# A top-4-of-32 mixture of experts on one core: chunks of 32 rows in four column tiles, results summed in PSUM

## The chip, the cores and the metric

One core of a Trainium2 chip runs the whole kernel in one launch. The metric is the device time in microseconds (us), lower is better. The core has TensorE (PE, matmuls, with PEld for its weight loads), VectorE (DVE), ScalarE (ACT), GpSimd (POOL) and SyncE (SP, which only issues transfers here), an on-chip memory of 128 partitions (`arena` in the program), eight PSUM banks of 128 x 512 floats in which matmuls accumulate, and 16 DMA engines. All data are float32.

## The reference

One layer of a decoder for 256 prompt tokens and 32 sample tokens (8 sequences of 4). A token mixer (sparse attention and a gated recurrence) comes first. The second half is the mixture of experts, cut here to what matters:

```python
def moe_ffn(h, w_router, b_router, w_up, b_up, w_down, b_down):
    xt = h.reshape(-1, D)                                  # 288 tokens, D = 1024
    top_v, top_i = lax.top_k(xt @ w_router + b_router, 4)
    wts = jax.nn.softmax(top_v, axis=-1)
    gate_dense = sum over the four choices of one_hot(top_i, 32) * wts
    for e in range(32):
        z = xt @ w_up[e] + b_up[e]                         # 1024 x 2048
        gate = jnp.minimum(z[:, :1024], 7.0)
        up = jnp.clip(z[:, 1024:], -7.0, 7.0)
        act = (up + 1.0) * gate * jax.nn.sigmoid(1.702 * gate)
        out = out + gate_dense[:, e:e + 1] * (act @ w_down[e] + b_down[e])
# then y = y + g2 * rms_norm(out, norm_ffn_post)
```

The kernel computes each expert only for the tokens that chose it. There are 4 x 288 = 1152 choices. For the given inputs the experts get, in order, 4, 32, 31, 65, 36, 41, 45, 31, 37, 33, 26, 29, 41, 99, 58, 48, 41, 41, 45, 22, 24, 26, 22, 39, 18, 38, 56, 24, 20, 37, 13 and 30 tokens.

## The kernel before

**Weights.** An expert's weights are 12 MB: four pieces of `w_up` (256 input rows each) and two of `w_down` (512 rows each), 2048 KB a piece, 192 pieces in all. SP loads them into a ring of ten places (`R_` = 10), in order (`load_piece`, L702). The first ten are requested during the end of the mixer; the last two of these wait for other work, piece 9 for the copy of x to memory. From then on piece n is requested when piece n - 10 has been used for the last time, that is by the last chunk of its expert: SP waits for `piece_used`, which TensorE counts up 12 times a chunk.

**Chunks.** The router ranks the choices of each expert on the chip and writes a table (`tab`) of the first and last chunk of each; the engines' loops run over it. A chunk is up to 64 (`SLOT`) rows of one expert. With 64 rows, experts 3 and 13 have two chunks and all others one: 34 chunks. For each chunk TensorE does, in this order:

- `slot_rows`: small matmuls that give each slot the row of memory where its result goes (L1438);
- the bias (L1450) and the up products (L1460): 32 calls of 128 x 64 weights (the tokens) and 512 columns moving (the expert's weights). The two halves of the output columns lie in two column tiles of 64, so all 128 partitions of a bank are used. Each call is two matmul instructions;
- `dispatch` of the next chunk: its 64 tokens' rows are picked out of `h2r` by a product with a 0/1 matrix (`oneslot`, made by VectorE) (L1417);
- four transposes of the activation (L1470), for which VectorE clamps gate and up and multiplies (L2447 to L2454) and ScalarE takes the sigmoid (L1849, with a table load ahead of it);
- `chunk_T`, four transposes of the next chunk's rows (L1423);
- the down products (L1487), 16 calls of 512 columns.

ScalarE then copies the result from PSUM (`yc`, L1859). GpSimd stores it by an indirect DMA to a table `slots` in memory, one row for each choice (L2544), one chunk behind.

**The end.** The last chunk isn't stored: its rows are weighted by a product. The other results are gathered from `slots` by token (L736, L738), weighted and added up by VectorE (L2475, L2477), the down biases are added by a product with the dense weights (L1504), then come the squares, the root, the gate, the residual x (from `xd` in memory) and the stores.

Of the kernel before, what the change touches and what calls it, by code (L numbers as in the profile page):

```python
# [16 lines left out]
F32 = mybir.dt.float32  # L17
I32 = mybir.dt.int32
U32 = mybir.dt.uint32
# [5 lines left out]
P = 128  # L25
# [23 lines left out]
SLOT = 64  # L49
CMAX = E + (TOPK * (TP + NS) - E) // SLOT  # L50
NCHUNK = CMAX + 1
EMPTY = 8192.0
NRES = TOPK * (TP + NS)
# [19 lines left out]
def const_table():  # L73
# [10 lines left out]

    _put("dest", 2 * 4 * (P * (np.arange(12)[None, :] // 4) + p[:, None])
         + 2 * (np.arange(12)[None, :] % 4) - EMPTY)
# [38 lines left out]
    "pe_step": ('idx_ps', 'sct_ps', 'peT_ps', 'prow_ps', 'pconst_ps', 'modT_ps', 'comp_ps', 'sq_ps', 'own_ps', 'score_ps', 'own_part', 'own_pre', 'imp_ps', 'own_comp', 'cpart', 'cfin', 'cnt_ps', 'base_ps', 'wT_ps', 'sum0', 'sum1', 'comb_ps'),  # L125
    "act_step": ('silu_c', 'comp_a', 'sg_gate', 'hf_sig', 'own_parts', 'own_a', 'lb', 'gl', 'last_yc', 'wT'),
    "dve_step": ('zeroed', 'pt_f', 'idx', 'sct', 'peT', 'prow', 'pconst', 'affine', 'comp_v', 'sq', 'own_T', 'imp', 'own_v', 'mod_w', 'lb_d', 'f', 'hk', 's_free', 's_kq', 'vm', 'onS', 'ccol', 'nch', 'tab', 'val', 'wdiag', 'diag', 'ow'),
# [127 lines left out]
def build(nc, A, O):  # L255

    with ExitStack() as ctx:
        arena_w = 53200
        arena = ctx.enter_context(nc.sbuf_tensor("arena", [P, arena_w], F32))
        banks = [ctx.enter_context(nc.psum_tensor(f"bank{i}", [P, 512], F32)) for i in range(8)]  # L260
# [49 lines left out]
        rowu = take(12).bitcast(U32)  # L310
        empty = take(P)[:, 0:1]
        take(NB * NPG - NS - 12)
# [31 lines left out]
        wst = tiny(1)  # L344
# [58 lines left out]

        slots = internal("slots", (NRES + NCHUNK, D))
        results = slots[0:NRES].rearrange("r (v c) -> (r v) c", v=2)
# [105 lines left out]
        gt, up, aT, yc, xr, sg = (view(low + 512 * i, 512) for i in range(6))  # L511

        up_fours = up.rearrange("p (t v) -> p v t", v=4)
        xr_pairs = xr.rearrange("p (m t v) -> p m v t", m=2, v=2)
        in_chunk = [view(low + 12 * NCHUNK * i, 12 * NCHUNK, 12, NCHUNK) for i in range(2)]
        spare = low + 6 * 512
        fr["at"] = spare + 2 * 2 * D
        xcT = ftake(512, KD, SLOT)
        bias = ftake(512)
        oneslot = ftake(3 * SLOT, 3, SLOT)  # L520
        slot_of = ftake(3 * NCHUNK, 3, NCHUNK)
        wdiag = ftake(NS)
        dense = ftake(3 * E, 3, E)
# [7 lines left out]
        end_at = ring_at + 2 * 4 * D  # L531
        assert not {n % R_ for n in range(PIECES - 6, PIECES)} & {2, 3, 4, 5}
        assert places[2] == end_at and places[3] == end_at + 4 * D and places[5] == places[4] + 4 * D
        gath = view(end_at, 8 * D, 8, D)
        gath_s = view(places[4], D)
        xl = view(places[4] + D, 3 * D, 3, D)
        gate_last = view(places[4] + 4 * D, 2 * D, 2, D)
        bdown = view(places[4] + 6 * D, 512)
        onr = view(scr_at, 3 * 4 * E, 3, 4, E)
        val_at = CONSTS["chunk0"][0] + NCHUNK  # L540
        val = view(val_at, 3 * E, 3, E)
        assert val_at + 3 * E <= x_at - 2 * D
        dense4 = view(scr_at, 3 * P, 3, 4, E)
        ow = view(scr_at + 4 * P, 3 * 2 * SLOT, 3, 2, SLOT)
        owT = view(routed, 3 * P)
        wT = view(routed + 3 * P, 3 * P)
        zeros = view(routed, 512)
        assert routed + 6 * P <= scr_at and scr_at + 4 * P + 6 * SLOT <= ring_at
        scr_end = view(low, D)
        accr = view(n_t, 2 * D, 2, D)  # L550
# [18 lines left out]
        def _(sp):  # L569
# [123 lines left out]
            def load_piece(n):  # L693

                e, q = n // 6, n % 6
                if q < 4:
                    src = w_up[e, 2 * P * q:2 * P * (q + 1)].rearrange("(p k) n -> p k n", k=2)
                    dst = ring[n % R_].rearrange("p (k n) -> p k n", k=2)
                else:
                    src = w_down[e, 4 * P * (q - 4):4 * P * (q - 3)].rearrange("(p k) n -> p k n", k=4)  # L700
                    dst = ring[n % R_].rearrange("p (k n) -> p k n", k=4)
                sp.dma_start(dst, src).then_inc(S(f"ld_piece{n % R_}"), 16)  # L702

            sp.wait_ge(S("mT"), KD)
            for n in range(R_):
                if n == 6:
                    sp.wait_ge(S("out_ps"), 5)
                    sp.wait_ge(S("h2"), 1)
                    for r in range(4):
                        sp.dma_start(bias[32 * r:32 * r + E], A["b_up"][0][:, 512 * r:512 * r + 512]).then_inc(S("ld_bias"), 16)  # L710
# [10 lines left out]
            for n in range(R_, PIECES):  # L721
# [3 lines left out]
                sp.wait_ge(S("piece_used"), until * 12 + 2 * (q + 1))  # L725
                load_piece(n)

            until = sp.value_load(tab[0:1, 3 * E - 2:3 * E - 1], min_val=0, max_val=CMAX - 1)
            last_chunk = sp.value_load(tab[0:1, 3 * E - 1:3 * E], min_val=E - 1, max_val=CMAX - 1)
            sp.wait_ge(S("piece_used"), until * 12 + 12)  # L730
            for q in range(4):
                sp.dma_start(bdown[32 * q:32 * q + E], A["b_down"][0][:, 512 * (q % 2):512 * (q % 2) + 512]).then_inc(S("ld_bdown"), 16)
            sp.wait_ge(S("st_yc"), last_chunk * 32 + 16)
            by_token = slots[0:NRES].rearrange("(t k) d -> t k d", k=TOPK)
            for i in range(2):
                sp.dma_start(gath[:, 4 * i:4 * i + 4], by_token[P * i:P * i + P]).then_inc(S(f"ld_gath{i}"), 16)  # L736
            for k in range(TOPK):
# [1840 lines left out]
```

## Time and profile before

| what | us |
|---|---|
| median of 3 runs | 1501.06 (1496.23 to 1505.27) |
| the profiled execution's own time | 1502.18 |
| its span in the profile | 1500.3 |
| TensorE matmuls busy | 1391.5 (93%) |
| TensorE weight loads, beside them | 616.0 (41%) |
| VectorE busy | 372.8 (25%) |
| ScalarE busy | 298.0 (20%) |
| GpSimd busy | 80.3 (5%) |
| mean DMA rate over the span | 342 GB/s |

The mixer fills the first 520 us, the experts most of the rest. "Busy" is the time in which at least one instruction of an engine was running; a duration includes the latency of the pipeline, so many short instructions in flight together have a busy time far below the sum of their durations.

### The profile page before, as it was taken

To read this page: it belongs to the slowest core of one execution; us is meant where nothing else is said; L and a number is where in the kernel's file an instruction comes from. 1 tells how busy PE (TensorE), PEld (TensorE's weight loads), DVE (VectorE), ACT (ScalarE), POOL (GpSimd) and SP (SyncE) were. 2 spreads that over 40 slices of the span, in tenths; PEclk is the share of its full clock that TensorE was granted. 3 is DMA by queue.
4 is the path that set the end of the run, shared out by engine and by line. 5 is a ranking of instruction groups with operands and counts; after the bars stand their busy time and mean duration, and the time that the engine had idled before them with its cause. 6 is when DMAs were issued, how large, how long until landed. Compare 5 with 4: busy or idle time off the path is not lost.

```text
span 1500.3 us, 20784 instructions
## 1 busy us (share of the span) xinstructions
PE 1391.5 (93%) x8590; PEld 616.0 (41%) x8590; DVE 372.8 (25%) x858; ACT 298.0 (20%) x572; POOL 80.3 (5%) x107
## 2 busy tenths in 40 slices
PE   5999998799989999999999999999999998999894
PEld 4554555466766433333333333333333322333231
DVE  5220012377643531111121111211111111111125
ACT  5100005566421221101111111110111110111001
POOL 2000004000000000000000000000000000000000
PEclk9899999999999999999999999999999999999997
DMA  9985755124297899799999999999999999999995
GB/s 282 335 303 204 266 201 178 49 73 154 65 274 269 350 420 427 319 395 427 426 427 426 426 427 426 428 426 426 429 425 428 425 428 425 428 427 426 427 405 182
DMA packets 94787, 513.31 MB, mean 342 GB/s; under 512 B 12033, under 2 KB 41113, under 8 KB 67634
## 3 DMA queue, kind: packets, MB, share of 16 engines
q1 hardware_dynamic: 87986, 490.04, 81.8%
q0 software_dynamic: 6720, 22.06, 4.2%
q8 instruction: 67, 1.10, 0.3%
q14 instruction: 14, 0.11, 0.0%
HBM read 501.19 MB, written 19.22 MB: 347 GB/s over the span
## 4 chain that ended last, share of the span: by engine, by line
PE 70%; DMA 23%; DVE 3%; ACT 2%; issue 1%; SPq 1%; POOL 1%; POOLq 0%; DVEq 0%; ACTq 0%
PE bank L1460 21%; DMA arena<-in_w_up 18%; PE bank L1487 13%; PE bank L1417 5%; PE bank L818 4%; PE bank L1227 4%; PE bank L1058 3%; PE bank L1059 3%; DMA arena<-slots 2%; PE bank L1324 2%; DMA arena<-in_cache_cmp,arena 2%; PE bank L1450 1%; PE bank L1470 1%; PE bank L831 1%; PE bank L1423 1%
## 5 line engine op out<-in xcount | busy, mean ns | idle before, releaser
L1460 PE MATMUL bank<-arena 128*64 128x512 f32 x2176 | 481.5, 596 | 33.4 <-DMA arena<-in_w_up 33.4
L1460 PEld LDWEIGHTS bank<-arena 128*64 128x64 f32 x2176 | 150.6, 137 | 361.1 <-issue 300.4
L1487 PE MATMUL bank<-arena 128*64 128x512 f32 x1088 | 241.2, 595 | 0.4 <-DMA arena<-in_w_down 0.4
L2443 DVE TENSOR_SCALAR arena<-bank,arena 128x1 uint32<-128x1 f32 x33 | 7.2, 219 | 565.0 <-DMA slots<-arena 564.9
L1487 PEld LDWEIGHTS bank<-arena 128*64 128x64 f32 x1088 | 74.7, 136 | 141.1 <-issue 135.7
L1849 ACT ACTIVATE arena<-arena 128x512 f32<-128x512 f32 x34 | 21.4, 630 | 515.7 <-DVE arena L2447 515.7
L1417 PE MATMUL bank<-arena 128*64 128x512 f32 (+1 forms) x420 | 103.0, 607 | 0.0
L2543 POOL DMA_DIRECT2D slots<-arena x33 | 18.1, 547 | 1100.7 <-ACT arena L1859 1100.7
L1227 PE MATMUL bank<-arena 128*128 128x288 f32 x256 | 69.8, 420 | 2.9 <-DMA arena<-in_w_in 1.7
L2447 DVE TENSOR_SCALAR arena<-bank 128x512 f32<-128x512 f32 x34 | 23.5, 692 | 189.5 <-PE bank L1460 189.5
L1859 ACT COPY arena<-bank 128x512 f32<-128x512 f32 x33 | 19.3, 585 | 214.9 <-PE bank L1487 214.9
L818 PE MATMUL bank<-arena 64*128 64x504 f32 x256 | 57.0, 601 | 1.7 <-DVE arena L1921 1.7
L1227 PEld LDWEIGHTS bank<-arena 128*128 128x128 f32 x256 | 47.6, 194 | 18.9 <-issue 4.3
L1417 PEld LDWEIGHTS bank<-arena 128*64 128x64 f32 (+1 forms) x420 | 23.6, 133 | 76.5 <-issue 76.1
L1058 PE MATMUL bank<-arena 128*128 128x512 f32 (+1 forms) x112 | 55.0, 572 | 0.0
L1059 PE MATMUL bank<-arena 128*128 128x512 f32 (+1 forms) x112 | 54.1, 565 | 0.0
L1849 ACT ACT_TABLE_LOAD x33 | 42.3, 1283 | 0.6
L1450 PE MATMUL bank<-arena 32*64 32x512 f32 x272 | 39.5, 610 | 2.0 <-issue 2.0
L818 PEld LDWEIGHTS bank<-arena 64*128 64x128 f32 x256 | 25.8, 192 | 30.7 <-issue 30.7
L791 PE MATMUL bank<-arena 128*128 128x128 f32 x128 | 21.3, 329 | 15.6 <-DMA arena<-in_cache_cmp,arena 14.6
L2544 POOL DMA_INDIRECT slots<-arena x33 | 34.5, 1045 | 10.1 <-issue 10.1
L1470 PEld LDWEIGHTS bank<-arena 128*128 128x128 f32 x136 | 19.0, 209 | 31.4 <-DVE arena L2454 31.4
(455 smaller groups left out, 1242.0 us busy)
## 6 DMA issues: line engine op xcount, KB each, us to landing
arena<-in_w_up SPq DMA_DIRECT2D x128, 2048.0 KB, 33.3
arena<-in_w_down SPq DMA_DIRECT2D x64, 2048.0 KB, 33.0
arena<-in_w_ada SPq DMA_DIRECT2D x12, 2048.0 KB, 11.6
arena<-in_w_in SPq DMA_DIRECT2D x6, 2048.0 KB, 12.2
arena<-in_w_in SPq DMA_DIRECT2D x16, 512.0 KB, 4.3
arena<-in_state_win SPq DMA_DIRECT2D x4, 1024.0 KB, 10.6
arena<-in_w_out SPq DMA_DIRECT2D x1, 4096.0 KB, 17.4
arena<-slots SPq DMA_DIRECT2D x2, 2048.0 KB, 25.1
```

The source lines that it names most:

```text
L818: last = mm(banks[2 * g + v][:, 0:NB * NCMP], w1[half, s], src, start=s == 0, stop=s == 31)
L1058: mm(b0[:, 0:w], hT[:, k, 0:P], columns(k, 0, w), start=first, stop=final)
L1059: mm(b1[:, 0:w], hT[:, k, P:2 * P], columns(k, 0, w), start=first, stop=final)
L1227: last = mm(banks[7][:, 0:TP + NS], gate_piece[j % 2][:, k], hT[:, k], start=k == 0, stop=k == KD - 1)
L1324: last = mm(banks[(6, 2)[i] + n][:], mT[:, k, P * i:P * i + P], wo[k][:, 512 * n:512 * n + 512], start=k == 0, stop=k == KD - 1)
L1417: last = mm(banks[5][SLOT * s:SLOT * s + SLOT, :], oneslot[0:ROWS[i], i], h2r[0:ROWS[i], i, 512 * s:512 * s + 512], start=n == 0, stop=n == 2)
L1450: mm(banks[r // 2][SLOT * (r % 2):SLOT * (r % 2) + SLOT, :], ident[32 * r:32 * r + E, 32 * r + e:32 * r + e + 1].broadcast_to([E, SLOT]), ...
L1460: last = mm(banks[part][SLOT * s:SLOT * s + SLOT, :], xcT[:, q], ring[n % R_][:, at:at + 512], start=False, stop=q == 7)
L1470: last = nc.tensor.transpose(banks[(3, 6)[k // 2]][:, P * (k % 2):P * (k % 2) + P], up_fours[:, k], ident)
L1487: last = mm(banks[4][SLOT * s:SLOT * s + SLOT, :], lhs, ring[n % R_][:, at:at + 512], start=f == 0, stop=f == 7)
L1849: fn(sg, gt, ACT.Sigmoid, scale=1.702).then_inc(S("sig"), 1)
L2544: pool.indirect_dma_start(out=results, out_offset=bass.IndirectOffsetOnAxis(ap=rowu[:, 0:1], axis=0), in_=yc, in_offset=None, bounds_check ...
```

## The change

`SLOT` becomes 32. The given inputs then have 52 chunks; the experts have, in order, 1, 1, 1, 3, 2, 2, 2, 1, 2, 2, 1, 1, 2, 4, 2, 2, 2, 2, 2, 1, 1, 1, 1, 2, 1, 2, 2, 1, 1, 2, 1 and 1 of them.

A chunk's matmuls take four column tiles of 32. Its up result lies in one bank: partition group j holds columns j of four, gate and up side by side. Its `dispatch` and down products have 256 columns an instruction. The down pieces are laid out in another order (`(h p v) n`), so that a partition reads two runs of 8 KB instead of one of 16 KB.

Nothing is stored to `slots`. VectorE makes `ow`, the 0/1 matrix times the choice's weight; TensorE transposes it (`weights_T`), and in the next chunk multiplies it with `yc`: four row tiles of 32, each into a bank of its own, for the prompt tokens (`add_prompt`, banks 4 to 7), and four diagonal tiles for the sample tokens (`add_sample`, bank 3). These five banks hold the sums of all tokens from the start, where products with zeros clear them, to the end. The down biases are added to them once, after expert 0. At the end there is nothing to gather: ScalarE squares the sums and VectorE multiplies them with the gate, in two halves that change places. `b_down` is loaded early, the gate rows ahead of the last piece.

```diff
-SLOT = 64
+SLOT = 32
...
-                    src = w_down[e, 4 * P * (q - 4):4 * P * (q - 3)].rearrange("(p k) n -> p k n", k=4)
+                    src = w_down[e, 4 * P * (q - 4):4 * P * (q - 3)].rearrange("(h p v) n -> p h v n", h=2, v=2)
...
+                if n == PIECES - 1:
+                    sp.wait_ge(S("up_used"), until * 4 + 3)
+                    sp.dma_start(gate_p, modd[0:1, 3 * D:4 * D].broadcast_to([P, D])).then_inc(S("ld_last"), 16)
...
-                sp.wait_ge(S("piece_used"), until * 12 + 2 * (q + 1))
+                if q < 4:
+                    sp.wait_ge(S("up_used"), until * 4 + (q + 1))
+                else:
+                    sp.wait_ge(S("down_used"), until * 2 + (q - 3))
                 load_piece(n)
...
+            def up_products(c, e):
+                for q in range(8):
+                    n = 6 * e + q // 2
+                    if q % 2 == 0:
+                        pe.wait_ge(S(f"ld_piece{n % R_}"), 16 * (n // R_) + 16)
+                    for j in range(4):
+                        last = mm(banks[0][32 * j:32 * j + SLOT].rearrange("p (h c) -> p h c", h=2), xcT[:, q % 2, q // 2],
+                                  up_cols[n % R_][:, q % 2, j], start=q == 0, stop=q == 7)
+                    if q == 0:
+                        for r in range(4):
+                            mm(banks[0][32 * r:32 * r + SLOT, :], ident[32 * r:32 * r + E, 32 * r + e:32 * r + e + 1].broadcast_to([E, SLOT]),
+                               bias[32 * r:32 * r + E, :], start=False, stop=False)
...
+            def down_products(c, e):
+                pe.wait_ge(S("aT"), c + 1)
+                for m in range(2):
+                    n = 6 * e + 4 + m
+                    pe.wait_ge(S(f"ld_piece{n % R_}"), 16 * (n // R_) + 16)
+                    for v in range(2):
+                        for h in range(2):
+                            for j in range(4):
+                                last = mm(banks[1][32 * j:32 * j + SLOT, 256:512], aT[:, v, 2 * m + h], down_cols[n % R_][:, h, v, j],
+                                          start=m + v + h == 0, stop=m + v + h == 3)
...
+            def add_prompt(i, shares, rows, r, start, stop):
+                for q in range(4):
+                    last = mm(banks[4 + q][:, 256 * i:256 * i + 256], shares[32 * q:32 * q + r, P * i:P * i + P],
+                              rows[32 * q:32 * q + r, 0:256], start=start, stop=stop)
+                return last
+
+            def add_sample(shares, rows, r, start, stop):
+                for q in range(4):
+                    last = mm(banks[3][32 * q:32 * q + NS, 0:256], shares[32 * q:32 * q + r, TP:TP + NS],
+                              rows[32 * q:32 * q + r, 0:256], start=start, stop=stop)
+                return last
...
                 with pe.Fori(before, upto) as c:
                     pe.wait_ge(S("xcT"), c + 1)
...
+                    pe.wait_ge(S("owT"), c + 1)
+                    up_products(c, e)
                     pe.wait_ge(S("oneslot"), c + 2)
+                    pe.wait_ge(S("yc"), c + 1)
                     dispatch()
...
+                    for i in range(2):
+                        add_prompt(i, owT, yc, SLOT, False, False)
+                    add_sample(owT, yc, SLOT, False, False)
                     pe.wait_ge(S("xr"), c + 2)
                     chunk_T()
...
+                    pe.wait_ge(S("act"), c + 1)
+                    for v in range(2):
+                        last = nc.tensor.transpose(banks[1][:, P * v:P * v + P], act_pairs[:, v], ident)
+                    last.then_inc(S("aT_ps"), 1)
+                    pe.wait_ge(S("ow"), c + 1)
+                    weights_T()
+                    down_products(c, e)
+
+            pe.wait_ge(S("yc"), upto + 1)
+            pe.wait_ge(S("owT"), upto + 1)
             for i in range(2):
...
+                add_prompt(i, owT, yc, SLOT, False, i == 1)
+            add_sample(owT, yc, SLOT, False, True).then_inc(S("sums"), 1)
```

## Rows read from the trace of the kernel before

**Rows 1.** The page: GB/s moved in 40 equal slices of the span.
```profile
GB/s 282 335 303 204 266 201 178 49 73 154 65 274 269 350 420 427 319 395 427 426 427 426 426 427 426 428 426 426 429 425 428 425 428 425 428 427 426 427 405 182
```

**Rows 2.** Windows, 50 us: PE, PEld, DVE, ACT, POOL busy (count), PEclk, DMA share, GB/s.
```profile
550.00:600.00 50.00, 49.91 (x259) 16.92 (x256) 7.09 (x14) 6.62 (x9) 3.23 (x4) 1.00 1.01 426
...
1350.00:1400.00 50.00, 44.78 (x232) 14.49 (x230) 5.78 (x13) 6.17 (x8) 3.18 (x4) 1.00 1.01 426
```

**Rows 3.** Waits of TensorE from 560 us: us in total, times, longest.
```profile
PE bank L1460 <- DMA arena<-in_w_up: 33.4, 23, 2.6
PE bank L1522 <- DMA arena<-slots: 6.6, 1, 6.6
```

**Rows 4.** The chain that ended last: start us, us, what.
```profile
556.25 13.89 PE bank L1460 x64
570.14 2.87 PE bank L1417 x12
...
582.75 13.88 PE bank L1460 x64
```

**Rows 5.** The window of 5 us from 625, columns as in rows 2.
```profile
625.00:630.00 5.00, 4.96 (x28) 2.15 (x25) 1.72 (x4) 1.18 (x2) 0.00 (x0) 1.00 0.63 269
```

**Rows 6.** Timeline of SP: requests of pieces 24 to 27, then 28.
```profile
593.24 15.08 SPq L702 DMA_DIRECT2D arena<-in_w_up  x4
639.38 0.33 SPq L702 DMA_DIRECT2D arena<-in_w_down  x1
```

**Rows 7.** Timeline of TensorE: groups in four column tiles of 32.
```profile
477.31 3.66 PE L1379 MATMUL bank<-arena 128*32 128x256 f32 x64 [1.33 <-DVE arena L2280]
...
61.44 1.96 PE L831 MATMUL bank<-arena 128*32 128x128 f32 x64
```

**Rows 8.** Timeline of TensorE: row tiles of 32, and expert 0's bias.
```profile
433.62 1.14 PE L1260 MATMUL bank<-arena 32*128 32x512 f32 x8
...
528.13 1.09 PE L1450 MATMUL bank<-arena 32*64 32x512 f32 x8 [2.04 <-issue]
529.14 8.80 PE L1460 MATMUL bank<-arena 128*64 128x512 f32 x40
```

**Rows 9.** Timeline: between the up and the down products of the last chunk.
```profile
1458.40 0.69 DVE L2447 TENSOR_SCALAR arena<-bank 128x512 f32<-128x512 f32 x1 [17.11 <-PE bank L1460]
...
1460.53 0.69 DVE L2454 TENSOR_TENSOR arena<-arena 128x512 f32<-128x512 f32 x1
1461.27 0.56 PEld L1470 LDWEIGHTS bank<-arena 128*128 128x128 f32 x4 [0.92 <-DVE arena L2454]
...
1461.82 0.76 DVE L2457 COPY arena<-bank 128x256 f32<-128x256 f32 x2 [0.60 <-PE bank L1470]
```

**Rows 10.** Timeline of the end.
```profile
1466.63 1.08 PE L1487 MATMUL bank<-arena 128*64 128x512 f32 x4 [0.39 <-DMA arena<-in_w_down]
...
1489.00 1.28 ACT L1869 ACT_TABLE_LOAD   x1
...
1491.86 0.57 ACT L1872 ACTIVATE arena<-bank 32x512 f32<-32x512 f32 x1
...
1497.91 0.33 SPq L747 DMA_DIRECT2D out<-arena  x1
```

**Rows 11.** DMA: 70 to 80 us; queues of 700 to 800 us; a small load.
```profile
DMA packets 1896, 3.85 MB, mean 385 GB/s; under 512 B 31, under 2 KB 31, under 8 KB 1894
...
q0 software_dynamic: 369, 0.48, 1.3%
q8 instruction: 5, 0.08, 0.3%
...
arena<-in_b_up SPq DMA_DIRECT2D x4, 64.0 KB, 2.0
```

**Rows 12.** Windows of 5 us in the late experts, columns as in rows 2.
```profile
1325.00:1330.00 5.00, 3.67 (x18) 1.07 (x16) 0.00 (x0) 0.00 (x0) 0.00 (x0) 1.00 1.00 419
1330.00:1335.00 5.00, 4.37 (x14) 1.46 (x16) 0.49 (x2) 0.00 (x0) 0.00 (x0) 0.70 1.01 430
```

More of the change, by code:

```diff
@@ new lines, in add_sample, with down_biases @@
+            def add_sample(shares, rows, r, start, stop):
[3 more added lines that the diff above has]
+                return last
+            def down_biases():
+                after(pe, "dense4")
+                for i in range(3):
+                    last = nc.tensor.transpose(banks[0][:, P * i:P * i + ROWS[i]], dense4[0:ROWS[i], i].rearrange("p q e -> p (q e)"),
+                                               ident[0:ROWS[i], 0:ROWS[i]])
+                last.then_inc(S("wT_ps"), 1)
+                pe.wait_ge(S("ld_bdown"), 64)
+                after(pe, "wT")
+                for i in range(2):
+                    add_prompt(i, wT, bdown, E, False, False)
+                add_sample(wT, bdown, E, False, False)
@@ L1513, in _ @@
-            after(pe, "wT")
-            pe.wait_ge(S("ld_bdown"), 64)
-            for i in range(3):
-                biases(i)
-            for i in range(2):
-                chunk_part(i).then_inc(S(f"sum{i}"), 1)
-            chunk_part(2)
-            pe.wait_ge(S("ld_gath2"), 64)
-            for v in range(2):
-                last = mm(banks[6 + v][0:NS, :], wdiag, gath_s[:, 512 * v:512 * v + 512], start=False, stop=True)
-            last.then_inc(S("comb_ps"), 1)
+                    pe.wait_ge(S("act"), c + 1)
@@ L1526, in _ @@
+            after(pe, "sample_ss")
+            for j in range(4):
+                last = mm(banks[2][32 * j:32 * j + NS, 0:1], C("stack32"), ss[:, 3:4], start=True, stop=True)
+            last.then_inc(S("sample_parts"), 1)
         @block.scalar
@@ new lines, in _ @@
+            with act.Fori(0, first) as c:
+                chunk_step(c)
+            after(act, "wT_ps")
+            nc.scalar.copy(wT, banks[0][:, 0:TP + NS]).then_inc(S("wT"), 1)
+            with act.Fori(first, total) as c:
+                chunk_step(c)
+            act.wait_ge(S("sums"), 1)
+            for half in range(2):
+                if half:
+                    act.wait_ge(S("half_gated"), 1)
+                for i in range(2):
+                    last = fn(squares[2 * half + i], prompt_sum(i, half), ACT.Square,
+                              accum_out=sq2[:, i, half:half + 1])
+                last.then_inc(S("half_squared"), 1)
@@ L1874, in _ @@
-            last.then_inc(S("sq2"), 1)
-            root(2, 8)
+            after(act, "sample_parts")
+            fn(rt_[:, 2:3], banks[2][:, 0:1], ACT.Sqrt, bias=eps_t, scale=1.0 / D).then_inc(S("rms"), 1)
         @block.vector
@@ L2471, in _ @@
[L2471 to L2480 removed]
+                dve.wait_ge(S("aT_ps"), c + 1)
```

381 lines of the change are left out of this document (144 added, 237 removed).

## The prediction

> **What bounds the kernel now.** I read the page's slices first: from the fifteenth slice on the DMA engines move 420 to 429 GB/s, bar two slices at 319 and 395 and the end [rows 1]. TensorE is nearly full beside them, so the first question is which of the two sets the time; the windows by 50 us answer it by stage [rows 2]. From 550 to 600 us TensorE is full; by 1350 it is busy 44.78 of 50 us at the same 426 GB/s, and in all it waits 33.4 us for expert weights [rows 3]. The chain of waits gives the period of one chunk of 64 rows: from one L1460 group to the next 582.75 - 556.25 = 26.50 us [rows 4]. A piece of weights is 2048 KB (2.097 MB), 4.91 us at 427 GB/s; with the 1.3% that the stores of results take and 0.3% for instructions [rows 11] it is 5.0, so an expert's six pieces take 30 us. One chunk (26.5) is below that, two (53) are above. Hence the stage runs at the pace of DMA except where an expert has two chunks: after piece 27, requested in the group at 593.24, the queue runs dry at 628 (0.63 of the window from 625) and stands until expert 3's second chunk lets go and piece 28 is requested at 639.38, about 12 us [rows 5, 6]. The last weights land at 1466.6; behind them lie 33.7 us of tail, up to 1500.3 [rows 10].
>
> So the change is worth what it does to three things: the DMA's pace, the stretches in which TensorE holds the ring up, and the tail. With 32 rows a chunk there are 52 chunks instead of 34, and experts 3 to 6, 8, 9 and 12 to 18 have two or more. The number that decides is the length t of one new chunk, against 29.8 us an expert.
>
> **One new chunk.** Matmul instructions come two to each call. Four column tiles side by side are already in the trace: 64 instructions of 128x256 take 3.66 us with the last one's 0.38 latency, 52 ns each; 64 of 128x128 take 1.96, 27 each [rows 7]. Both are a quarter of two cycles a column at 2.4 GHz, so 512 columns cost about 106 ns and 256 columns 52 to 53. By this:
> - up products: 8 x 4 x 2 = 64 of 512 columns, 6.8 us (now 13.89 [rows 4]). The eight bias instructions on four diagonal tiles were 1.01 us from their start to the next [rows 8]; I take 0.9. With 0.1 for the waits at the pieces: 7.8.
> - dispatch: 24 of 256 columns, 1.25 (now 2.87).
> - new, the sums: 16 of 256 columns in four row tiles for the prompt, 8 for the sample. The nearest row is eight instructions of 32x512 in four row tiles, 1.14 us with a latency of 0.64 [rows 8]; the same columns cost 1.0, plus 0.45 for the sample.
> - chunk transposes, 2 instead of 4: 0.35, by half of the 0.56 that four weight loads of L1470 take [rows 9] and the start. Draining column tiles before row tiles and back: 0.2, an estimate from a quarter to three quarters of one 256-column pass (0.21).
> - so 3.25 us after the up products the activation can be transposed. VectorE's chain of four operations ran 2.82 us at 512 columns (1458.40 to 1461.22); a copy of 256 columns takes 0.38 instead of 0.69, so I take 1.7 in all [rows 9], so it is hidden behind those products; without them it would be the wait. ScalarE's table load stays in its idle time before the gate.
> - then transposes, VectorE's copy, down products: the copy began 0.55 after the first transpose, and takes 0.38: down begins 1.0 later; the weights' three transposes hide inside.
> - down: 64 of 256 columns, 3.35 plus 0.1 (twice that now).
>
> t = 7.8 + 3.25 + 1.0 + 3.45 = 15.5; I add 0.2 for twice as many switches of tile shape as before and take **15.7**. Ends: 15.0, the columns alone (14.6) and the one wait for VectorE that nothing covers; 16.8, if the sums run two tiles at a time (+1.0) and no transition overlaps. VectorE's own work (shares, slots, four operations, two copies, under 4 us) and ScalarE's stay far below t.
> The trace's 27 and 52 ns [rows 7] are a full four times one tile, and the sum goes by them. The Trainium skill ("TensorE: Matmul & The Clock Gate", Part 3, "Measured speedup vs the span model") measured 3.07 times for four row tiles; by that t would be about 19 and the time 1575. The trace disagrees for column tiles; for row tiles it has only [rows 8].
>
> **The DMA's pace.** The stores of results (1.3% of the queue time) go. Down pieces now have runs of 8 KB instead of 16. The trace has 2 KB packets at 385 GB/s, 85 ns on one of 16 engines, against 614 for 16 KB at 427 [rows 11]; a line through both gives 8 KB 312 ns instead of 307, 0.07 us a down piece. Between no cost and this line I take the line: 4.93 and 5.00, mean 4.96. The four new b_down loads (256 KB) are 0.6 us in a queue that has slack there; gate and x loads ride with the last pieces.
>
> **Where TensorE holds the ring.** Piece n is requested when piece n - 10 is used for the last time. Piece 27 lands at 627 (628 less 0.7), piece 23 at 607. Expert 3's first chunk ends at 608.8 (half of the down products follow the last piece). Piece 46 waits for piece 36, in the last chunk of expert 6: seven chunks later plus bias and first piece (2.6), then 2.0 latency (as the 64 KB loads of b_up [rows 11]) and 5.0: 618.4 + 7t. From there DMA runs free to piece 77: + 31 x 4.96. Expert 12's first chunk ends 1.8 behind it, at 774 + 7t. The next stop is piece 118, which waits for piece 108, in expert 18's last chunk: 14 chunks on, plus 2.6. From there 74 pieces and 2.0 latency: the last piece lands at 776.6 + 21t + 2.0 + 367 = 1145.6 + 21t. Twenty-one chunks count, the others hide behind DMA. At 15.7 it is 1475.3, against about 1466.6 now (where the second half of the down products began [rows 10]): the down side of the doubled experts eats all that the lost 12 us stall and the stores give.
>
> **The tail.** After the last piece: 1.8 for half the down products, then yc copied (0.5), 24 instructions of sums with latency (2.0), squares and gate products on ScalarE and VectorE alternately in two halves (0.57 a square of 512 columns [rows 10], 0.69 a product [rows 9], 3.5 us), the table load of 1.28 [rows 10] and square root (1.6), four products of 0.7 with two reciprocals (3.2), the sample's (0.5), four store issues and 2.4 to the end as now [rows 10] (3.8): 15.1. With the 1.8 that is 16.9, where now it is 33.7: the gathers from memory, for which VectorE and TensorE wait [rows 3], are gone. Moved to VectorE's start are three memsets and to TensorE's start the zero products, 2.5 us; the first ten pieces are loaded then and the ring's request of piece 10 moves by less than 0.5 us.
>
> **TensorE's clock.** It was granted 0.70 (2.4 GHz with some at 1.2) in the 5 us after a stretch with 3.67 busy [rows 12]. Where one-chunk experts wait for pieces the new kernel is busy 1.8 of each 4.96 us: the clock will fall there. It costs nothing while DMA sets the pace (even at 1.2 GHz an up piece takes 3.5), but the second chunk of experts 3 and 12 begins slow (2 us each) and so may the tail (1.5): 5.5 us. The Trainium skill (the same page, Part 1, "HAM oscillation") has each wait for DMA between bursts bring the lower clock back, which would put all one-chunk experts at 1.2 GHz; the rows show it now and then, and here either comes to the same 5.5 us.
>
> **Sum.** Span = 1145.6 + 21t + 1.8 + 15.1 + 5.5 = 1168 + 21t = 1497.7 at 15.7. The profiled execution took 1502.18 for a span of 1500.3, and the median of the runs is 1.1 below it: **1498 us**, no change that can be told (0.5%, 7.5 us, is about the limit).
>
> **Rivals.**
> 1. Chunks of 16.2 to 17 us: shape switches and semaphore waits, more of them per us of work, aren't hidden. Each 0.1 us costs 2.1; from t = 16.2 the result is slower (1508), at 16.8 it is 1521. For it: the 64 instructions of 13.89 us are 217 ns each where the columns are 213 [rows 4]. Chance 0.27.
> 2. Chunks of 15.2 or less and little clock loss: 1478 to 1488. For it: 27 ns for 128 columns has no overhead at all [rows 7]. 0.20.
> 3. Four tiles fall short of four when weights stream in beside them: at the bias group's 126 ns for 512 columns (1.01 us by eight [rows 8]) instead of 106, the 13.8 us of tiled columns grow by 2.6, t is 18.3 and the time 1553. Against it speak the groups of [rows 7], which show no such overhead. 0.09. That page's 3.07 is the same mechanism, further out.
> 4. The ring absorbs all doubled experts (t under 14.1): DMA alone, 627 + 164 x 4.96 + 19 = 1459. It needs less than the columns' own time: 0.04.
> 5. The forecast, t of 15.3 to 16.1: 0.40, 1489 to 1507.
>
> Faster by over 0.5%: rivals 2 and 4 and 0.12 of the forecast, 0.36. Same: 0.27 and 0.03 of rival 1, 0.30. Slower: the rest, 0.34. The range takes rival 2 and rival 1 in: 1480 to 1522.
>
> **What would show it.** Periods of doubled experts in the chain of waits (t); 52 groups of up products; no GB/s below 420 except in the stops before pieces 28 to 46 and 88 to 118 (a few us at each of experts 4 to 6, some 20 at expert 13); a tail of 17 us behind the last weights; PEclk below 9 in slices after 1130 us. A chunk off by 0.5 us or a third stop of the queue makes the prediction wrong.

## The result, and the profile after

The changed kernel takes 1516.05 us (median of 4 runs, 1513.15 to 1517.89), the kernel before 1500.3 (4 runs beside it). The ratio is 1.0102, 95% interval 1.0065 to 1.0138. In five later rounds the same kernel took 1516.28 against 1500.62: 1.0112 (1.0085 to 1.0139). The forecast was 1498 us and "no change"; the kernel is 1% slower. The profiled execution took 1513.15 us for a span of 1511.3.

The page's slices of the changed kernel, the granted clock and the GB/s, answer [rows 1]:
```profile
PEclk9999999999999999999999989999999889999997
GB/s 282 346 307 217 257 170 196 54 75 139 142 264 333 307 423 426 373 388 393 388 425 427 426 423 290 276 391 355 389 395 424 425 423 428 425 425 425 425 426 235
```
The flat line of 426 now has two dents: slices 17 to 20 (experts 3 to 7) and 25 to 30 (experts 13 to 18). The long one as windows, columns as in [rows 2]:
```profile
925.00:930.00 5.00, 5.00 (x56) 1.45 (x48) 0.70 (x2) 0.24 (x1) 0.00 (x0) 1.00 1.00 426
930.00:935.00 5.00, 4.87 (x73) 2.75 (x71) 2.52 (x7) 0.93 (x3) 0.00 (x0) 1.00 0.49 210
935.00:940.00 5.00, 5.00 (x72) 1.87 (x68) 0.00 (x0) 0.38 (x1) 0.00 (x0) 1.00 0.00 0
...
955.00:960.00 5.00, 5.00 (x52) 1.55 (x52) 0.00 (x0) 0.00 (x0) 0.00 (x0) 1.00 0.49 161
```
TensorE is full and DMA stands still: the ring is full of pieces that expert 13's four chunks still need. SP's timeline gives the period where that repeats; these are requests of the two down pieces, as in [rows 6]:
```profile
657.78 2.10 SPq L701 DMA_DIRECT2D arena<-in_w_down  x2
...
690.51 2.09 SPq L701 DMA_DIRECT2D arena<-in_w_down  x2
...
723.24 2.10 SPq L701 DMA_DIRECT2D arena<-in_w_down  x2
...
1119.86 2.10 SPq L701 DMA_DIRECT2D arena<-in_w_down  x2
```
A doubled expert, one with two chunks, takes 32.7 us. The request at 723.24 is piece 46's, the one at 1119.86 piece 118's: the two ends of the prediction's path. One chunk in TensorE's timeline, from the dispatch at 695.41 to the next at 712.08 across the boundary between two experts (the chunk before it began at 679.36):
```profile
695.41 1.75 PE L1417 MATMUL psum<-arena 128*32 128x256 f32 x24
697.09 1.15 PE L1462 MATMUL psum<-arena 32*128 32x256 f32 x16
698.17 0.64 PE L1468 MATMUL psum<-arena 32*32 32x256 f32 x8
698.73 0.50 PE L1424 MATMUL psum<-arena 128*128 128x128 f32 x2
699.07 0.40 PE L1518 MATMUL psum<-arena 128*128 128x128 f32 x2
...
699.99 3.66 PE L1450 MATMUL psum<-arena 128*32 128x256 f32 x64
704.06 1.07 PE L1433 MATMUL psum<-arena 128*32 128x512 f32 x8 [0.41 <-issue]
705.06 1.06 PE L1437 MATMUL psum<-arena 32*32 32x512 f32 x8
706.05 6.22 PE L1433 MATMUL psum<-arena 128*32 128x512 f32 x56
712.08 1.75 PE L1417 MATMUL psum<-arena 128*32 128x256 f32 x24
```
Read start to start: inside an expert 695.41 - 679.36 = 16.05 us, across a boundary 16.67, with a wait of 0.41 on "issue", that is with no event in the profile that explains it. The kernel before has no such wait between chunks: its dispatches begin at 543.57, 570.07, 596.56, 623.07 and 649.57, and the last two, inside expert 3, are 26.50 apart like the others, which lie across boundaries. Last, the tail, where the second down piece lands (answers [rows 10]):
```profile
1493.63 3.33 PE L1450 MATMUL psum<-arena 128*32 128x256 f32 x32 [3.01 <-DMA arena<-in_w_down]
...
1497.43 1.15 PE L1462 MATMUL psum<-arena 32*128 32x256 f32 x16 [0.47 <-ACT arena L1867]
...
1502.58 1.28 ACT L1886 ACT_TABLE_LOAD   x1
...
1508.03 1.72 SPq L748 DMA_DIRECT2D out<-arena  x4
```
From landing to end 17.7 us, where it was 33.7: the gathers are gone, as forecast. So the tail gave back 16 us, and the last piece lands 27 us later, though the first dispatch began 9.0 us earlier in this execution (512.73 against 521.71).

### The profile page after: what moved, and what is told of

Same layout as the page of the kernel before. It is cut to its first block, busy times and chain, and to the rows that moved or that the text cites. A ratio compares the mean times of both kernels' runs of the same rounds, so it can differ in the third digit from the quotient of the medians.

```text
span 1511.3 us, 31712 instructions
## 1 busy us (share of the span) xinstructions
PE 1340.2 (89%) x13949; PEld 632.4 (42%) x13949; DVE 394.7 (26%) x982; ACT 254.5 (17%) x613; POOL 26.7 (2%) x40
## 4 chain that ended last, share of the span: by engine, by line
PE 65%; DMA 25%; DVE 4%; issue 2%; ACT 1%; POOL 1%; SPq 1%; DVEq 0%; ACTq 0%; POOLq 0%
PE psum L1433 18%; DMA arena<-in_w_down 13%; PE psum L1450 10%; DMA arena<-in_w_up 8%; PE psum L1417 4%; PE psum L819 4%; PE psum L1228 3%; PE psum L1059 3%; PE psum L1060 3%; PE psum L1462 3%; PE psum L1437 2%; PE psum L1325 2%; DMA arena<-in_cache_cmp,arena 2%; PE psum L1468 2%; PE psum L832 1%
## 5 line engine op out<-in xcount | busy, mean ns | idle before, releaser
L1433 PE MATMUL psum<-arena 128*32 128x512 f32 x3328 | 404.5, 621 | 86.0 <-DMA arena<-in_w_up 76.7
L1433 PEld LDWEIGHTS psum<-arena 128*32 128x32 f32 x3328 | 99.5, 112 | 356.3 <-issue 266.0
L1450 PE MATMUL psum<-arena 128*32 128x256 f32 x3328 | 194.1, 383 | 16.3 <-DMA arena<-in_w_down 9.5
L1450 PEld LDWEIGHTS psum<-arena 128*32 128x32 f32 x3328 | 102.4, 110 | 88.2 <-DMA arena<-in_w_down 15.0
L1417 PE MATMUL psum<-arena 128*32 128x256 f32 (+1 forms) x1272 | 94.2, 391 | 3.2 <-DVE arena L2425 3.2
L1228 PE MATMUL psum<-arena 128*128 128x288 f32 x256 | 67.9, 411 | 2.9 <-DMA arena<-in_w_in 2.4
L1462 PE MATMUL psum<-arena 32*128 32x256 f32 x864 | 62.5, 403 | 1.1 <-ACT arena L1872 0.6
L1437 PE MATMUL psum<-arena 32*32 32x512 f32 x416 | 57.8, 627 | 0.0
L819 PE MATMUL psum<-arena 64*128 64x504 f32 x256 | 55.2, 585 | 1.7 <-DVE arena L1932 1.7
L1059 PE MATMUL psum<-arena 128*128 128x512 f32 (+1 forms) x112 | 54.9, 571 | 0.9 <-issue 0.9
L1228 PEld LDWEIGHTS psum<-arena 128*128 128x128 f32 x256 | 46.6, 190 | 18.5 <-DMA arena<-in_w_in 4.7
L1060 PE MATMUL psum<-arena 128*128 128x512 f32 (+1 forms) x112 | 54.1, 564 | 0.0
```

The costliest lines, as they stand in the source:

```text
L819: last = mm(banks[2 * g + v][:, 0:NB * NCMP], w1[half, s], src, start=s == 0, stop=s == 31)
L1059: mm(b0[:, 0:w], hT[:, k, 0:P], columns(k, 0, w), start=first, stop=final)
L1060: mm(b1[:, 0:w], hT[:, k, P:2 * P], columns(k, 0, w), start=first, stop=final)
L1228: last = mm(banks[7][:, 0:TP + NS], gate_piece[j % 2][:, k], hT[:, k], start=k == 0, stop=k == KD - 1)
L1417: last = mm(banks[5 if first else 1][32 * j:32 * j + SLOT, 256:512], oneslot[0:ROWS[i], i], h2r[0:ROWS[i], i, 256 * j:256 * j + 256], star ...
L1433: last = mm(banks[0][32 * j:32 * j + SLOT].rearrange("p (h c) -> p h c", h=2), xcT[:, q % 2, q // 2], up_cols[n % R_][:, q % 2, j], start= ...
```

## The experiments

All times below are medians; "before" was timed in the same rounds, at 1498.8 to 1500.7 us.

**Experts by turns.** The order is 0, 16, 1, 17, ...; pieces, bias rows and weight columns go with it.
```diff
-                    src = w_up[e, ...]
+                    src = w_up[PERM[e], ...]     # PERM = [16 * (i % 2) + i // 2 for i in range(E)]
```


> Changed kernel with the experts processed in the order 0, 16, 1, 17, ... 15, 31: the same 52 chunks and the same bytes, and the same result; b_up and b_down come in eight loads each instead of four. In the changed kernel the queue of weights ran dry before pieces 28, 34, 40, 46, 88, 94, 100, 106, 112 and 118, about 47 us in all, because the experts with two and more chunks stand side by side. Theory A (the ring is held up by the run of doubled experts, 32.7 us each against 29.8 of DMA): in this order most doubled experts are followed by a single one and the ring absorbs them, except around the two of three and four chunks; the same recursion gives four stops with 28 us in all and an end 11 to 17 us earlier, about 1500. Theory B (TensorE's whole work, 52 chunks, or the DMA's rate sets the time, not the order): no change, 1516.


Measured: 1507.11 (7 runs), ratio 1.0053 (1.0038 to 1.0068): 9 us less than the changed kernel. The same work in another order is faster, so it isn't the amount of TensorE's work that sets the time. It is less than the 11 to 17 expected; in the profiled run the mixer's end was late (the first dispatch began at 518.60 against 512.73, and pieces 10 and 11 were requested at 538.83 against 526.40), and from the first dispatch to the end it is 10.9 us less. How much of the late mixer comes from its doubled number of bias loads is not settled.

**No sums in the loop.** The 24 instructions of `add_prompt` and `add_sample` of each chunk are left out, so only the last chunk's results and the biases are in the output.
```diff
-                    for i in range(2):
-                        add_prompt(i, owT, yc, SLOT, False, False)
-                    add_sample(owT, yc, SLOT, False, False)
```


> Changed kernel without the products that add each chunk's results to the sums (add_prompt and add_sample in the chunk loop; only the last chunk's are left), so the mixture's output misses all chunks but the last. It takes 1.64 us off each chunk (1.08 for the prompt, 0.56 for the sample), but then VectorE's chain (1.75 us from the end of the up products) ends after dispatch (1.68) and the chunk transposes, so about 1.5 us of it are won. Theory A: 21 chunks lie on the path, 21 x 1.5 = 31 us, and the cores' clock may fall a little more often: 1516 to about 1485. Theory B (DMA rate): no change. If TensorE's whole work set the time it would be 52 x 1.5 = 78 us.


Measured: 1498.37 (10 runs), 0.9995 (0.9978 to 1.0012): 17.7 us less. TensorE's timeline shows why not 31:
```profile
694.87 1.75 PE L1417 MATMUL psum<-arena 128*32 128x256 f32 x24
697.11 0.50 PE L1424 MATMUL psum<-arena 128*128 128x128 f32 x2 [0.49 <-ACT arena L1842]
...
710.42 1.75 PE L1417 MATMUL psum<-arena 128*32 128x256 f32 x24
```
The sums cover ScalarE's copy of the dispatched rows; without them 0.49 us of that copy is in the open. The doubled expert fell from 32.7 to 30.6, that is 1.07 a chunk, and 21 chunks make 22; the requests of pieces 46 and 118 lie 383.2 us apart (720.50 and 1103.73) where they were 396.6. Between the two profiled runs the difference adds up: 7.1 less from the first dispatch to the request of piece 46, 13.4 less from there to that of piece 118, 1.7 more behind it, and a first dispatch 4.3 later (517.06), together 14.4 (spans of 1496.9 and 1511.3). The sums therefore cost 1.07 net a chunk, not the 1.64 that they last.

**1.7 us more a chunk, in two places.** Four dummy products of 128x128 weights and 256 columns follow the sums, in experts 12 to 18 (16 chunks) in one kernel, in experts 19 to 31 (17 chunks) in the other.
```diff
+                    if 12 <= e < 19:      # the other kernel: 19 <= e < 32
+                        for _ in range(4):
+                            mm(banks[2][:, 256:512], ident, ctab[:, 0:256], start=True, stop=True)
```


> Changed kernel with four more matmuls of 128x256 with 128 weight columns (eight instructions, about 1.75 us) in each chunk of experts 12 to 18, into unused PSUM. 16 chunks, 15 of them behind the first of expert 12. Theory A: 14 to 15 chunks x 1.75 = 25 us later, about 1541. Theory B: TensorE has room beside DMA: no change.

> The same four more matmuls in each chunk of experts 19 to 31 instead (17 chunks). Theory A: there DMA sets the pace (17 chunks of 16.4 us against 13 experts of 29.8), so nothing but the last chunk's 1.75 us is seen, less what a clock that stays high gives back: 1515 to 1518. Theory B (TensorE's whole work): 17 x 1.75 = 30 us later.


Measured: 1544.7 (ratio 1.0301, 1.0277 to 1.0326) and 1517.89 (1.0125, 1.01 to 1.015): 29 us and 2 us. The two kernels add nearly the same work; only what lies where the ring is held up is paid. The first is more than the 25 expected. SP's timeline of the first shows the doubled expert at 36.15:
```profile
971.84 2.10 SPq L701 DMA_DIRECT2D arena<-in_w_down  x2
...
1007.99 2.10 SPq L701 DMA_DIRECT2D arena<-in_w_down  x2
```
That is 1.71 more a chunk. From piece 82's request (900.17) to piece 118's (1152.56) lie 14 chunks, and they take 24.0 us more than in the changed kernel, 1.71 each. Another 4.1 lie at the first chunk of expert 12, and only part of them is its own dummy products. TensorE's timeline there:
```profile
881.15 3.64 PE L1433 MATMUL psum<-arena 128*32 128x512 f32 x16 [4.27 <-DMA arena<-in_w_up]
884.57 3.10 PE L1417 MATMUL psum<-arena 128*32 128x256 f32 x24
887.60 2.09 PE L1462 MATMUL psum<-arena 32*128 32x256 f32 x16
```
The dispatch takes 3.0 us instead of 1.7 and the prompt sums 2.0 instead of 1.1, at a granted clock of 0.50 (885 to 890): in this execution the low clock reached the path, and it cost about 2.7 us.

**Keeping TensorE's clock up.** Dummy products fill the waits of one-chunk experts (all but expert 7, which the kernel leaves out) and of the first chunk of experts 3 and 12.
```diff
+                        if filled and q < 7:              # behind each piece of up weights but the last
+                            fill(5, banks[2], True)       # 5 products, 128x128 weights, 256 columns
...
+                    if filled and m == 0:
+                        fill(4, banks[3], False)
```


> Edit: in every expert with one chunk, and in the first chunk of experts 3 and 12, TensorE does five products of 128x128 weights and 256 columns into an unused half of a PSUM bank behind each piece of up weights but the last, and four behind the first piece of down weights (by the run with such products added, 0.43 us each). They lie in time in which TensorE waits for a piece anyway (a piece comes every 4.96 us and costs about 2). Theory A (the low clock that follows those waits is paid where the chunk that follows is on the path: about 2.3 us at expert 3, 2.4 at expert 12, some 1.5 in the tail): granted clock 1.00 in experts 19 to 31, 4 to 6 us earlier, about 1511. Theory B (the low clock lies where DMA sets the pace and costs nothing): clock up, time 1516, no change. If the fill were paid itself in the chunks on the path, the time would rise by up to 8 us for each of the two.


Measured: 1552.6, ratio 1.0342 (1.0318 to 1.0366), 37 us more. The mean clock rose to 0.986, but a filled chunk takes 26.2 us and most of this is paid: behind a run of doubled experts TensorE needs the short chunks of 16 us to get back to DMA's pace. Piece 46 is requested 28.9 us later than in the changed kernel (752.17; the first dispatch began 5.9 later), piece 118 a further 8.5 and the end a further 6. So the fill was paid above all in experts 0 to 3, whose pieces are already there when the stage begins, then behind expert 9 (8.1 of the 8.5, at expert 10) and behind expert 29 (3.9 of the 6). The idle time of one-chunk experts is not free: it begins only when TensorE has caught up. As a test of the clock's price the run failed: neither theory had the fill's own price at such a size. Its granted clock was 1.00 at experts 3 and 12; what the clock costs is better read in the changed kernel's own rows (next section).

**Late loads of gate and x.** The gate rows (512 KB) and x (1 MB) are requested when the last piece has landed.
```diff
-                    sp.dma_start(gate_p, modd[0:1, 3 * D:4 * D].broadcast_to([P, D])).then_inc(S("ld_last"), 16)
...
+            sp.wait_ge(S(f"ld_piece{(PIECES - 1) % R_}"), 16 * ((PIECES - 1) // R_) + 16)
+            sp.dma_start(gate_p, modd[0:1, 3 * D:4 * D].broadcast_to([P, D])).then_inc(S("ld_last"), 16)
             sp.dma_start(xl, xd[0:TP]...)
```


> Edit: the load of the gate rows (512 KB) and that of x (1 MB and the sample's rows), both issued around the request of the last piece of weights, are issued only when that piece has landed. Theory A (they share the DMA engines with the last pieces, and 1.6 MB at 0.43 MB a us delay the last weights by 3.8 us): the last piece lands 3 to 4 us earlier; the loads (3.8 us and 2 of latency) are back before VectorE needs the gate (4 us after the landing, so up to 2 of it is given back): 2 to 4 us earlier, 1512 to 1514. Theory B (loads wait behind the piece in each queue, so they take nothing from it): no earlier landing, and the gate rows come late by 2 us: 1516 to 1518.


Measured: 1517.72, ratio 1.011 (1.0084 to 1.0136), no difference in the time from the changed kernel. The profiled run leaves out what the mixer does: from piece 118's request (1127.10) the last piece lands 372.2 us later (1499.28) instead of 373.8, and the tail is 16.6. The difference lies at the end: from piece 177 (used from 1427.80 here, from 1420.53 in the changed kernel, both behind a wait) to the last one it is 71.5 us against 73.1. The loads cost the pieces about 1.6 us, not 4; the rest is not theirs.

**The loop's end one expert ahead.**
```diff
+            before = pe.value_load(tab[0:1, E:E + 1], ...)
+            upto = pe.value_load(tab[0:1, 0:1], ...)
             for e in range(E):
-                before = pe.value_load(tab[0:1, E + e:E + e + 1], ...)
-                upto = pe.value_load(tab[0:1, e:e + 1], ...)
+                if e:
+                    before, upto = upto, following
+                if e + 1 < E:
+                    following = pe.value_load(tab[0:1, e + 1:e + 2], ...)
```


> Edit: TensorE loads the end of each expert's loop from the table one expert ahead instead of at its start. Theory A (of the 0.6 us by which the period is longer across an expert's boundary than inside an expert, the load of the loop's bounds is 0.4 to 0.5, and nine boundaries lie on the path): boundary 16.1 to 16.2 instead of 16.65, 3.5 to 5 us earlier, 1511 to 1512. Theory B (it is the loop's own branch and fetching of code, which stays): boundary 16.6, 1516.


Measured: 1513.62, ratio 1.0092 (1.0069 to 1.0115). 2.4 us less, which the intervals can't tell from nothing; the period can, and in the profiled runs the time from the first dispatch to the end is 991.9 us against 998.6 (the first dispatch itself came 7.3 later). TensorE's timeline across a boundary:
```profile
700.32 1.75 PE L1417 MATMUL psum<-arena 128*32 128x256 f32 x24
...
704.91 3.66 PE L1450 MATMUL psum<-arena 128*32 128x256 f32 x64
708.39 1.04 PE L1433 MATMUL psum<-arena 128*32 128x512 f32 x8
...
716.39 1.75 PE L1417 MATMUL psum<-arena 128*32 128x256 f32 x24
```
16.07 instead of 16.67: the wait on "issue" is gone, a doubled expert takes 32.12. Waiting for the loop's bounds at its start was all of the boundary's cost, 0.6 us.

**The product with 32 rows last.**
```diff
-                for n, i in enumerate((0, 2, 1)):
+                for n, i in enumerate((0, 2, 1) if first else (0, 1, 2)):
```


> Edit: in the dispatch of the next chunk the product with the 32 sample rows comes last instead of between the two with 128 prompt rows, so that the shape of the tiles changes once from 128 rows to 32 on the way to the sums instead of there and back. Theory A (of the 0.43 us by which the dispatch was longer than 24 instructions of 52 ns, most are two extra changes of shape): dispatch 1.3 to 1.4 instead of 1.68, 0.3 a chunk and 21 chunks on the path, 6 us earlier, 1510. Theory B (it is waiting for the semaphores ahead of it and the latency of the last instruction): 1.68 as before, 1516.


Measured: 1515.32, ratio 1.0092 (1.0067 to 1.0117), which can't be told from the changed kernel. In the timeline the dispatch takes 1.55 us, start to start:
```profile
684.17 1.61 PE L1417 MATMUL psum<-arena 128*32 128x256 f32 x24
685.72 1.15 PE L1462 MATMUL psum<-arena 32*128 32x256 f32 x16
```
So 0.13 of the 0.43 us above the columns' time are the change of shape there and back. The other 0.3 stay open.

**Expert 13 behind expert 21.** Only the place of the four-chunk expert changes.
```diff
+PERM = [*range(13), *range(14, 22), 13, *range(22, E)]
```


> Edit: the experts come in another order: expert 13, the one with four chunks, comes behind expert 21, between the one-chunk experts 19 to 21 and 22; its pieces, its bias row and its column of the weights go with it. The chunks and everything TensorE does are the same. Theory A (a doubled expert is paid where TensorE is already behind DMA when it begins; behind three one-chunk experts it isn't): the ring then has one long stop at expert 13 of some 18 us, against 25 at expert 13 and 9 more that follow it; worked through with 16.05 us a chunk, 0.6 a boundary and 4.96 a piece, the last piece lands 17 us earlier, the time is 1499, with 1504 if the order pays no more than half, as the order by turns did (9 us where the same working gave 17, with a mixer that ended 5 us later). Theory B (the sum of TensorE's work decides, or the pace of the pieces): 1516, no change.


Measured: 1503.45 (12 runs), ratio 1.0018 (1.0003 to 1.0033): 12.8 us less, with every chunk as long as it was. The recursion's 17 us was too much by 4.

**All of it.** Expert 13 moved, bounds ahead, product order, late loads, and three dummy products behind each piece of the last expert but its last.


> Edits together: expert 13 behind expert 21, the loop's end loaded one expert ahead, the product with 32 rows last in the dispatch, gate and x rows loaded when the last piece has landed, and three dummy products behind each piece of the last expert but the last, to hold TensorE's clock. Theory A, by the same working: 17 us from the order; with fewer chunks on the path behind it the shorter chunk (15.93 without a boundary's 0.5) gives 4 instead of 7; late loads 1.6; a tail at the full clock 1.4: about 24 us earlier than the changed kernel, 1492, 0.5% faster than the kernel before. Theory B (each gain turns into a wait for DMA): no better than the order alone, 1499 to 1504.


Measured: 1493.61 (6 runs), ratio 0.9953 (0.9937 to 0.9969) to the kernel before: faster than both kernels. The slices of its page and the last piece in TensorE's timeline:
```profile
GB/s 283 336 319 202 265 194 188 40 73 155 99 260 269 320 409 426 366 401 400 404 424 424 426 426 425 423 426 424 414 422 426 205 410 426 426 424 424 427 425 275
...
1475.34 1.93 PE L1455 MATMUL psum<-arena 128*32 128x256 f32 x32 [1.34 <-DMA arena<-in_w_down]
```
Of the second dent one stop is left (slice 32), and the last down products run at 1.93 us. The doubled expert takes 31.84, the last piece lands at 1475.3.

**The changed kernel again.**


> The changed kernel itself once more, beside the other two on one chip, to set the scale for differences of a few us: 1513 to 1518 by every theory; its mixer ends 5 to 9 us later than in the profiled execution above if that one was an early one, and the request that opens the stops' last stretch comes 396 to 398 us behind the one that closes the first.


Measured: 1516.28. Its two requests are 1122.44 - 726.25 = 396.2 us apart; 396.6 above. In the profiled runs with late loads and with more work in experts 19 to 31, whose edits lie elsewhere, it is 396.4 and 396.2. The path is steady within half a microsecond; what moves the total by some us is the mixer ahead of it. Counted from the first dispatch (one profiled execution each, in us):

| kernel | first dispatch | from there to the end |
|---|---|---|
| before | 521.71 | 978.6 |
| changed | 512.73 | 998.6 |
| changed, again | 516.04 | 998.1 |
| by turns | 518.60 | 987.7 |
| no sums | 517.06 | 979.8 |
| 1.7 us more in experts 12 to 18 | 516.49 | 1028.8 |
| 1.7 us more in experts 19 to 31 | 516.81 | 999.1 |
| clock kept up | 518.59 | 1036.1 |
| late loads | 518.46 | 997.4 |
| bounds ahead | 520.04 | 991.9 |
| 32 rows last | 519.62 | 994.6 |
| expert 13 moved | 516.54 | 984.6 |
| all of it | 518.84 | 973.3 |

The two executions of the changed kernel differ by 0.5 here, so the gains of bounds ahead (6 to 7) and of the product order (about 4) are seen, where the medians hide them.

## Why the prediction was wrong

The mechanism held: two runs of stops at the experts named, 21 chunks on the path, a tail of 17 us. What failed is the size of one term, the length t of a chunk; it turned a forecast of no change into a kernel that is 1% slower. Of its terms, on the span of 1497.7:

- **Start of the path** (end of expert 3's first chunk): 608.8 forecast. The timeline has piece 23 used from 604.17 for 1.94: 606.1, so -2.7. This is luck of the execution: the first dispatch began at 512.73 in it, at 521.71 in that of before, whose rows the forecast used. In the second execution of the changed kernel (516.04) the point is 609.1.
- **Twenty-one chunks at 15.7.** This step failed. From 606.1 to 723.24, less 2.6, seven chunks are 16.36 each; from expert 12's first chunk (its last down group starts at 886.61 and takes 1.94) to 1119.86, less 2.6, fourteen are 16.34: +13.5 us. (The 2.6 for bias and first piece was itself 3.1, 720.15 to 723.24; with that they are 16.3.) By parts, forecast and measured start to start: up products with bias 7.8 and 8.0, dispatch 1.25 and 1.68, prompt sums 1.0 and 1.08, sample sums 0.45 and 0.56, chunk transposes 0.35 and 0.34, to the down products 1.0 and 0.92, down 3.45 and 3.48. Two allowances of 0.2 for draining and switches stood against 0.75 of excess, so inside an expert the chunk was only 0.35 short. The largest miss is the dispatch, put at its columns alone. The other 0.3 is the 0.6 us at each expert's boundary, which the sum didn't have at all; the run with bounds ahead removed just that.
- **From piece 46's request to the end of expert 12's first chunk**: 162.6 forecast, 165.3 measured, +2.7. By the trace below some 1.8 is the start of an idle ring, and 1.5 is one piece that came late: piece 75 is used from 876.67, behind a wait, 6.4 us after piece 74 (870.24). Why it came late is open.
- **The last 74 pieces**: 369.0 forecast, 373.8 measured, +4.8. Gate and x were costed at nothing; the run with late loads finds 1.6 there. The pace in mid-stream is not the cause: six pieces take 29.6 and 29.5 us (used from 1182.78, 1212.39 and 1241.90, all behind a wait), 4.93 each. But the first twelve take 62.9 (from 1119.86), so the start costs 3.8, where 2.0 was forecast from loads of 64 KB. The 3.6 that are left lie in slower places, such as the twelve pieces up to 1302.38, which take 60.5 instead of 59.2; they aren't explained. Together: 1.8 - 2.2 (the better pace) + 1.6 + 3.6 = 4.8.
- **The tail**: 16.9 forecast, 17.7 measured, of which 1.4 is the low clock (3.33 us for products that take 1.94): +0.8.
- **The clock**: 5.5 forecast; only those 1.4, already counted, were paid in this execution: -5.5.

The start of the idle ring as windows of the changed kernel, columns as in [rows 2], and the pieces in TensorE's timeline:
```profile
1120.00:1121.00 1.00, 1.00 (x16) 0.35 (x12) 0.00 (x0) 0.00 (x0) 0.00 (x0) 1.00 0.58 82
1121.00:1122.00 1.00, 1.00 (x16) 0.29 (x12) 0.00 (x0) 0.00 (x0) 0.00 (x0) 1.00 0.69 156
1122.00:1123.00 1.00, 1.00 (x12) 0.26 (x8) 0.00 (x0) 0.00 (x0) 0.00 (x0) 1.00 0.77 328
1123.00:1124.00 1.00, 1.00 (x16) 0.35 (x12) 0.00 (x0) 0.00 (x0) 0.00 (x0) 1.00 1.04 442
```
```profile
1182.78 3.09 PE L1433 MATMUL psum<-arena 128*32 128x512 f32 x16 [2.97 <-DMA arena<-in_w_up]
...
1241.90 3.36 PE L1433 MATMUL psum<-arena 128*32 128x512 f32 x16 [2.19 <-DMA arena<-in_w_up]
```

The sum is 1497.7 - 2.7 + 13.5 + 2.7 + 4.8 + 0.8 - 5.5 = 1511.3, the span. Rival 1, chunks of 16.2 to 17 us, is what happened, at t = 16.35; its price of 2.1 us for each 0.1 us of chunk, 21 chunks paid in full, is borne out by the run with 1.71 us more (24.0 us for the 14 chunks behind expert 12's first). The forecast chose a value between its ends nearer to the lower one, though its own evidence for rival 1 named the very thing: switches and waits, more of them for each us of work.

The clock fell where it was looked for. TensorE's timeline of the changed kernel, two groups of up products that waited equally long, and the one that ends expert 12's first chunk; then the window of the first:
```profile
870.24 3.64 PE L1433 MATMUL psum<-arena 128*32 128x512 f32 x16 [2.97 <-DMA arena<-in_w_up]
...
886.61 1.94 PE L1450 MATMUL psum<-arena 128*32 128x256 f32 x32 [0.25 <-DMA arena<-in_w_down]
...
1212.39 1.92 PE L1433 MATMUL psum<-arena 128*32 128x512 f32 x16 [2.98 <-DMA arena<-in_w_up]
```
```profile
870.00:875.00 5.00, 3.64 (x16) 0.60 (x16) 0.00 (x0) 0.00 (x0) 0.00 (x0) 0.50 0.98 410
```
The granted 0.50 is 1.2 GHz, and the group takes nearly twice its 1.92 us. But the next piece set the pace, and at 886.61 the products were at full speed again: expert 12 paid nothing. That is luck too: in the run with more work in experts 12 to 18 the same place paid about 2.7 us. The case in the Trainium skill ("TensorE: Matmul & The Clock Gate", Part 1, "HAM oscillation") is a kernel that waits some 3 to 5 us for DMA and starts every burst behind such a wait at the low clock. The trace agrees behind most waits of 2.97 to 3.05 us and not behind all (1177.88, 1212.39 and 1297.48 ran at full speed), and between them the clock comes back: the profile's slices of PEclk are 9 but for an 8 in slices 24, 32 and 33 and the 7 of the last.

Rival 3 had a true part. Sixteen instructions in four row tiles take 1.08 us. The dummy products (128 weight columns, 256 columns moving, no tiles side by side) cost 1.71 us for eight instructions, 214 ns each; sixteen would be 3.4 us, so the gain of four row tiles is 3.2 times. The Trainium skill's 3.07 for them (the same page, Part 3, "Measured speedup vs the span model") is close to that. The column tiles keep the full four (64 down instructions in 3.48 us, 54 ns each). The 24 instructions of the sums last 1.64 us instead of the 1.27 of column tiles, 0.4 more, where rival 3 had 2.6. Applied to all 13.8 us of tiled columns, the Trainium skill's figure would give, as an estimate, a t of 19.9 and 1586 us, and not the 19 and 1575 of the prediction.

Where did the expected gain go? The tail gave 16 us. The ring took it back and more: with 32 rows, seventeen experts need two chunks or more at 32.7 us a pair against 29.8 of DMA, and expert 13 needs 64.8 (956.26 - 891.45). In the kernel before only experts 3 and 13 were above the pace.

## What to carry to other kernels

When a stage streams through a ring, the time is set by the runs of work above the stream's pace, not by the mean load: lay such units between light ones, and count idle time as free only once the engine has caught up. When calls shrink, list what stood behind them (a register load, a copy on another engine): each comes into the open at a size of its own. Where a forecast multiplies one chunk by 21, its small allowances are the largest doubt in it.

## What the runs showed of the hardware

- Loading a loop's bounds at its start cost TensorE 0.6 us a boundary (16.67 against 16.07 us) where matmul instructions are 53 ns apart. In the kernel before, which loads the same two values and whose instructions are 217 ns apart [rows 4], the period is 26.50 us on both kinds. That the length of the instructions makes the difference is argued, not shown.
- Four column tiles gave four times one tile (54 against 214 ns for 256 columns), four row tiles 3.2 times (1.08 us for 16 instructions of 256 columns).
- Pieces of 2048 KB came every 4.93 us in mid-stream. A request into an idle ring cost 3.8 us on top; GB/s was 82, 156 and 328 in the first three microseconds and 442 in the fourth. The 74 pieces from such a request on took 373.8 us.
- Behind waits of equal length (2.97 and 2.98 us) the same 16 instructions took 3.64 us in one place (granted clock 0.50) and 1.92 in another.
